# Row sums of softmax inverted by VectorE on 36 partitions and spread by DMAs, in place of selecting matmuls and Ln and Exp on ScalarE

## The chip, the cores and the metric

The kernel runs on the 8 cores of one Trainium2 chip. Each core computes half of one batch element (1024 of 2048 tokens, with two halo tokens for the convolution) and nothing is exchanged between cores. The metric is the device time of the slowest core in microseconds. A core has TensorE (PE, matmul), VectorE (DVE), ScalarE (ACT), GpSimd (POOL) and SyncE (SP); here POOL issues the loads of weights and SP nearly all other DMAs.

## The reference

One encoder layer: a projection feeds differential attention (8 heads, two softmaxes each) and a gated MLP with spatial mixing; an output projection, a gated MLP with a convolution, a gate with an extra embedding and a norm follow. The part around the change:

```python
s = jnp.einsum('bqhcd,bkhcd->bhcqk', qi, k).astype(jnp.float32) * scale   # c = 0, 1
pr = jax.nn.softmax(s, axis=-1)
a = pr[:, :, 0] - lam * pr[:, :, 1]
o = jnp.einsum('bhqk,bkhd->bqhd', a.astype(v.dtype), v)
...
o = rms_norm(o, g_subln) * (1.0 - lambda_init)       # per-head sub-layer norm
...
h = h + jnp.concatenate([attn_out, gmlp_out], axis=-1) @ w_out[i]
```

## The kernel before

All of a core's SBUF is one tensor (`big`) and all of PSUM another (`ps`, eight banks), cut by hand, so the profile names only these two. Each engine's program is written out by hand in one order and waits on semaphores that it names.

Attention is a loop of 768 steps. A **unit** is 32 steps: one block of NB = 342 queries and one head; there are 24 units (3 blocks by 8 heads), u = 0 to 23. A **step** is one key tile of 128 and one of the two softmaxes. At each step PE makes scores (keys on partitions, queries as 342 columns) into a ring of four banks, ACT takes the exponential of them into SBUF, and four steps later (LAG) PE multiplies by the values into bank 4 or 5. `hs` is the step within the unit. What belongs to unit u - 1 is finished while unit u runs.

The softmax is not normalised until the end. `row_sums` sums the exponentials over the keys: 16 narrow matmuls (32 columns of ones) after half the key tiles, at hs 19, and 16 at hs 4 of the next unit, into bank 6, in four groups of 32 partitions. In the kernel before:

- `split_rows` (DVE, hs 3) splits the four partial sums in bank 6 into three bf16 planes, by four operations on 128 x 342.
- `row_sum` (PE, hs 14 and 15) adds the partial sums of one softmax and spreads them over 128 partitions by one matmul with a selecting matrix `selw`; its result takes a bank of the ring.
- `row_log` (ACT, hs 14 and 15) takes Ln of it from PSUM, and `row_inverse` (ACT, hs 16) takes Exp(-x) of both, 684 columns: the reciprocals `LA`.
- `combine` (DVE, hs 18) multiplies both outputs `XO` by them, subtracts and squares; `split_square` (DVE, hs 24) splits the square into three bf16 planes.
- `sub_norm` (PE, hs 4 of the next unit, for unit u - 2) sums the squares over the partitions, `sub_log` and `sub_rstd` (ACT, hs 4 and 6) make the root, and `mixer_rows` (DVE, hs 10) writes the normalised output that the output projection reads.

Beside this, units 0 to 8 carry spatial mixing (`spatial`, bank 7), and from unit 9 the steps are filled with matmuls of the output projection (`fills`, 32 a unit). A projected tile is 16 matmuls into bank 7 (the last one into bank 4), and `project` on DVE adds the bank to the residual before the next tile may start. ACT squares a finished tile at steps 6 and 22 (`flush`), DVE adds the square (`add_square`); tiles that find no such step stand in `flush_end` after the loop. `rest` are the projection tiles after the loop, `last_tile` those of the third query block. SP loads the residual in pieces while attention runs.

Of the kernel before, what the change touches and what calls it, by code (L numbers as in the profile page):

```python
# [21 lines left out]
NB = 342  # L22
# [29 lines left out]
def build(known):  # L52
# [15 lines left out]
    sel_d = din("sel", [128, 2, 128])  # L68
    planes_d = din("planes", [128, 2])
# [12 lines left out]
    wpu_d = din("wpu", [128, 2, D])  # L82
    y_d = nc.dram_tensor("y", [16, 128, NOWN], F32, kind="ExternalOutput").ap()

    TOTAL = 225000 // 4
    with ExitStack() as es:
# [50 lines left out]
        selw = V(carve(512), BF16, 2, 128)  # L137
        planes = V(carve(32), F32, 8)[:, 0:2]
# [52 lines left out]
        XO = V(ZS, F32, 2, NB)  # L191
        OO = V(ZS + 2736, F32, NB)
        qz = [V(o, BF16, 2, NB) for o in (ZRO + 2052, carve(1376))]
        RM = V(ZR + 2 * 1368, F32, NB)
        LA = V(ZR, F32, 2, NB)
        RP = [V(ZRO + i * 684, BF16, NB) for i in range(3)]
        SP3 = [V(o, BF16, NB) for o in (ZH[5], ZH[5] + 684, ZH[6])]
# [72 lines left out]
        c_in = {n: sig("const_" + n) for n in ("gcols", "invf", "lamv", "gsub", "lncols", "cw", "wsT", "bias", "pT", "wpu", "sel", "planes")}  # L270
# [4 lines left out]
        hh_in = [sig("residual_halo%d" % i) for i in range(2)]  # L275
        y_out = [sig("y_stored%d" % i) for i in range(4)]
# [90 lines left out]
        assert at_ % 16 == 0 and at_ + 32 == len(proj), at_  # L367
        rest = [proj[at_:at_ + 16], proj[at_ + 16:at_ + 32]]
# [24 lines left out]
        def tensor_program(pe):  # L393
# [168 lines left out]
            def ring_free(item):  # L562
# [6 lines left out]
                elif before[0] == "row":  # L569
                    pe.wait_ge(*a_n.at(("ln",) + before[1:]))  # L570
                else:
                    pe.wait_ge(*a_n.at(("rm_ln", before[1])))
# [59 lines left out]

            def row_sum(u, c):
                ring_free(("row", u, c))
                if u == 0:
                    pe.wait_ge(*c_in["sel"].at(0))
                pe.wait_ge(*d_n.at(("s3", u)))
                mm(ps[:, ring_bank["row", u, c], 0:NB], selw[:, c, :], RP[2], True, True).then_inc(*pe_o.mark(("row", u, c)))

# [21 lines left out]
            for s in range(NSTEP + LAG):  # L661
# [20 lines left out]
                for item in behind(s):  # L682
                    if item[0] == "sub":
                        sub_norm(item[1])
                    else:
                        row_sum(item[1], item[2])
# [32 lines left out]
            for b, j, n in rest[0]:  # L719
                project(b, j, n)  # L720
            row_sum(23, 0)
            row_sum(23, 1)
            for b, j, n in rest[1]:
                project(b, j, n)
# [11 lines left out]
            def up_tile(f, w):  # L736
# [4 lines left out]
                else:  # L741
                    if f == 1:
                        pe.wait_ge(*a_n.at(("rm_ln", 23)))
# [115 lines left out]
        def scalar_program(ac):  # L859
# [1100 lines left out]
```

## Time and profile before

| | us |
|---|---|
| Median of 2 runs | 1924.84 (1924.47 to 1925.21) |
| The profiled execution, its own time | 1923.38 |
| Its span, core 0, the slowest | 1921.4 |
| Spans of the eight cores | 1913.9 to 1921.4 |
| Busy PE, DVE, ACT, POOL (page, share of the span) | 97%, 51%, 40%, 12% |

The profile is of one execution. Its spans count from a core's first instruction to its last. A busy time is the union of recorded operations; consecutive operations of one engine overlap in it, so that the spacing of their starts, and not the recorded length, tells what one of them costs an engine that has no idle time. Attention lasts from 443.5 to 810.9 us of the span; the output projection of the third block follows.

### The profile page before, as it was taken

How to read it: one execution, taken by the hardware profiler on the slowest of the kernel's cores; microseconds unless marked ns; L12 is line 12 of the kernel's file. 1: busy time of each engine (PE TensorE's matmuls, PEld its weight loads, DVE VectorE, ACT ScalarE, POOL GpSimd, SP SyncE). 2: the span in 40 equal slices, each digit the busy share in tenths (PEclk: the TensorE clock that was granted, in tenths of full speed). 3: DMA queues.
4: the chain of work that ended last, by engine and by line, in shares of the span. 5: the costliest groups of instructions: out<-in, count | busy, mean ns of one | idle time of the engine just before them, and what ended most of it. 6: DMA issues, size and time to landing. Idle time of an engine off the chain costs nothing.

```text
span 1921.4 us, 33997 instructions; the slowest of 8 cores (1913.9 to 1921.4 us)
## 1 busy us (share of the span) xinstructions
PE 1870.3 (97%) x11852; PEld 1092.7 (57%) x11908; DVE 979.9 (51%) x1335; ACT 769.9 (40%) x1454; POOL 230.6 (12%) x329
## 2 busy tenths in 40 slices
PE   5999999999999999999999999999999999999996
PEld 2444455655556666666666545666644666644665
DVE  2555231325765555546666422666621466644567
ACT  3632201008999999853222100222200122233665
POOL 5520000000000000010000000000000000001333
PEclk9999999999999999999999999999999999999998
DMA  9882062653005455574444444444444464444713
GB/s 225 195 185 45 2 120 49 110 84 74 31 18 109 90 97 100 96 145 76 76 75 73 76 76 77 77 78 78 74 72 83 78 107 74 71 75 83 121 46 131
DMA packets 62914, 170.67 MB, mean 89 GB/s; under 512 B 9120, under 2 KB 23840, under 8 KB 62624
## 3 DMA queue, kind: packets, MB, share of 16 engines
q0 software_dynamic: 35136, 125.65, 39.1%
q1 hardware_dynamic: 26320, 41.54, 8.0%
q8 instruction: 103, 1.69, 0.4%
q10 hardware_dynamic: 1296, 1.31, 0.2%
q14 instruction: 59, 0.48, 0.1%
HBM read 279.42 MB, written 8.39 MB: 150 GB/s over the span
## 4 chain that ended last, share of the span: by engine, by line
PE 92%; DMA 4%; DVE 1%; issue 1%; ACT 1%; SPq 0%; DVEq 0%; POOL 0%; ACTq 0%; POOLq 0%
PE ps L395 92%; DMA big<-xo 2%; DMA big<-xa 2%; DVE big L1155 1%; ACT big L861 1%; SPq L1759 0%; DVE big L1164 0%; SPq L1749 0%; POOL big L1691 0%; ACT L861 0%; DVEq L1854 0%; SPq L1742 0%; DVEq L1625 0%; DVEq L1624 0%; SPq L1747 0%
## 5 line engine op out<-in xcount | busy, mean ns | idle before, releaser
L395 PE MATMUL ps<-big 128*128 128x342 bf16 (+5 forms) x11852 | 1870.3, 324 | 39.4 <-DMA big<-wk 12.7
L395 PEld LDWEIGHTS ps<-big 128*128 128x128 bf16 (+1 forms) x11908 | 1092.7, 98 | 816.3 <-issue 91.5
L861 ACT ACTIVATE big<-big 128x1024 f32<-128x1024 f32 (+11 forms) x550 | 413.2, 779 | 866.7 <-DVE big L1155 677.1
L1155 DVE TENSOR_TENSOR big<-big 128x342 f32<-128x342 f32 (+10 forms) x398 | 285.5, 727 | 174.4 <-ACT big L861 149.6
L1158 DVE SCALAR_TENSOR_TENSOR big<-big 128x1024 f32<-128x1024 f32 (+3 forms) x252 | 272.0, 1080 | 150.6 <-ACT big L861 138.2
L1155 DVE TENSOR_TENSOR big<-ps,big 128x1026 f32<-128x1026 f32 (+6 forms) x247 | 202.0, 837 | 251.2 <-PE ps L395 234.0
L861 ACT ACTIVATE big<-ps 128x342 bf16<-128x342 f32 (+1 forms) x816 | 310.9, 514 | 7.3 <-PE ps L395 2.2
L1155 DVE TENSOR_TENSOR big<-big,ps 128x342 f32<-128x342 f32 (+1 forms) x96 | 82.8, 866 | 270.9 <-PE ps L395 270.9
L861 ACT ACTIVATE big<-ps,big 128x512 bf16<-128x512 f32 (+1 forms) x74 | 47.3, 641 | 215.1 <-PE ps L395 215.1
L1682 POOL DMA_DIRECT2D big<-wup x88 | 46.7, 530 | 543.3 <-PE ps L395 509.1
L1682 POOL DMA_DIRECT2D big<-wo x48 | 25.5, 532 | 410.2 <-PE ps L395 394.7
L1691 POOL TENSOR_SCALAR big<-big 128x512 bf16<-128x512 f32 x32 | 57.5, 1804 | 44.3 <-DMA big<-xa 23.1
L1682 POOL DMA_DIRECT2D big<-wdn x48 | 25.5, 531 | 290.1 <-PE ps L395 290.1
L1728 POOL TENSOR_TENSOR big<-big 128x384 f32<-128x384 f32 (+1 forms) x43 | 39.8, 927 | 84.4 <-ACT big L861 84.2
L861 ACT ACT_TABLE_LOAD x14 | 18.0, 1283 | 52.3 <-DVE big L1155 37.0
L1167 DVE CAST big<-big 128x342 bf16<-128x342 f32 (+2 forms) x82 | 31.4, 382 | 10.2 <-DMA big<-poso 3.5
L1342 DVE BATCH_NORM_STATS2 big<-big 128x6 f32<-128x512 bf16 x18 | 12.5, 694 | 45.2 <-ACT big L861 45.2
L1167 DVE COPY big<-ps 128x342 f32<-128x342 f32 x48 | 22.3, 506 | 2.4 <-PE ps L395 2.4
L1164 DVE TENSOR_SCALAR big<-big 128x1024 bf16<-128x1024 bf16 (+2 forms) x25 | 15.3, 639 | 5.2 <-ACT big L861 3.6
L1682 POOL DMA_DIRECT2D big<-wu x8 | 4.2, 539 | 98.6 <-PE ps L395 98.6
L1158 DVE SCALAR_TENSOR_TENSOR big<-big,ps 128x342 f32<-128x342 bf16 x24 | 13.7, 571 | 2.5
L1158 DVE SCALAR_TENSOR_TENSOR big<-ps,big 128x512 f32<-128x512 f32 (+1 forms) x24 | 14.1, 612 | 1.7 <-PE ps L395 1.6
(27 smaller groups left out, 77.6 us busy)
## 6 DMA issues: line engine op xcount, KB each, us to landing
big<-wup POOLq DMA_DIRECT2D x88, 512.0 KB, 6.1
big<-wo POOLq DMA_DIRECT2D x48, 512.0 KB, 6.2
big<-wdn POOLq DMA_DIRECT2D x32, 480.0 KB, 6.0
big<-xa SPq DMA_DIRECT2D x24, 512.0 KB, 7.5
big<-xo SPq DMA_DIRECT2D x16, 512.0 KB, 21.5
big<-wg POOLq DMA_DIRECT2D x16, 512.0 KB, 13.7
big<-wdn POOLq DMA_DIRECT2D x16, 448.0 KB, 5.6
y<-big SPq DMA_DIRECT2D x32, 192.0 KB, 2.0
```

Source lines behind the costliest of these rows:

```text
L395: return pe.matmul(out, lhsT=lhsT, rhs=rhs, start=start, stop=stop)
L861: return ac.activation(out=out, in_=in_, func=func, **kw)
L1155: return ve.tensor_tensor(out=out, in0=a, in1=b, op=op)
L1158: return ve.scalar_tensor_tensor(out=out, in0=a, scalar=s, in1=b, op0=op0, op1=op1)
L1164: return ve.tensor_scalar(out=out, in0=a, scalar1=s1, scalar2=s2, op0=op0, op1=op1)
L1167: return ve.tensor_copy(out=out, in_=a)
L1342: ve.bn_stats(out=bnst[:, t, half, :], in_=gel[:, t, half * 512:(half + 1) * 512]).then_inc(*d_g.mark(("stats", n)))
L1682: pl.dma_start(out=dst, in_=src).then_inc(*w_in[s].mark(n, 16))
L1691: pl.tensor_scalar(out=xg[:, k1, bk * 512:bk * 512 + 512], in0=XS[p % 8][:, 512:1024], scalar1=gcols[:, 0, k1:k1 + 1], scalar2=None, op0=A ...
L1728: pl.tensor_tensor(out=total, in0=total, in1=sqc[j % 2][:, 0:n], op=ALU.add).then_inc(*p_g.mark(("sum", bk, j)))
```

## The change

The row sums no longer go through PE and ACT. `take_rows` (DVE, hs 5) copies bank 6 to SBUF. SP moves the four partial rows of 342 to 36 partitions of 19 elements, one DMA for each pair of partial sums. `invert_rows` (DVE, hs 14) adds the two parts and takes the reciprocal on 36 x 19. SP stores the 684 reciprocals in DRAM, waits, and loads them back on all 128 partitions. `combine` and `split_square` move to hs 6 and 7 of the unit after, `sub_norm`, `sub_log`, `sub_rstd` and `mixer_rows` to hs 20, 20, 22 and 24 of it. DVE's spatial mixing stands 6 steps later in its order. The fill starts in unit 9 at step 22, which leaves three projection tiles (`rest`) after the loop where there were two. `XO` has two buffers. On SP, four DMAs and the waits between them now stand ahead of the residual load of the same unit, which before waited only for the exponential of step 12.

```diff
+        SUB_AT = 20
...
-            if hs == 4 and u >= 2:
+            if hs == SUB_AT and u >= 2:
                 return [("sub", u - 2)]
-            if hs in (14, 15) and u >= 1:
-                return [("row", u - 1, hs - 14)]
...
-        for s_ in range(9 * 32 + 6, NSTEP + 3):
+        for s_ in range(9 * 32 + 22, NSTEP + 3):
...
-        rest = [proj[at_:at_ + 16], proj[at_ + 16:at_ + 32]]
+        rest = [proj[at_ + 16 * i:at_ + 16 * i + 16] for i in range(3)]
...
-            def row_sum(u, c):
...
-                mm(ps[:, ring_bank["row", u, c], 0:NB], selw[:, c, :], RP[2], True, True).then_inc(*pe_o.mark(("row", u, c)))
...
-            def row_log(u, c):
...
-                act(LA[:, c, :], ps[:, ring_bank["row", u, c], 0:NB], AF.Ln).then_inc(*a_n.mark(("ln", u, c)))
-            def row_inverse(u):
-                ac.wait_ge(*a_n.at(("ln", u, 1)))
-                act(LA, LA, AF.Exp, scale=-1.0).then_inc(*a_n.mark(("inv", u)))
...
-            def split_rows(u):
+            def take_rows(u):
                 ve.wait_ge(*pe_o.at(("sum", 2 * u + 1)))
                 if u:
+                    ve.wait_ge(*parts_in.at(u - 1))
+                copy(LS, ps[:, 6, 0:NB]).then_inc(*d_n.mark(("ls", u)))
+
+            def invert_rows(u):
+                ve.wait_ge(*parts_in.at(u))
+                if u:
+                    ve.wait_ge(*inv_out.at(u - 1))
+                tt(inverse, parts[:, 0, :], parts[:, 1, :], ALU.add).then_inc(*d_n.mark(("l", u)))
+                ve.wait_ge(*d_n.at(("l", u)))
+                ve.reciprocal(out=inverse, in_=inverse).then_inc(*d_n.mark(("1/l", u)))
...
             def combine(u):
-                ve.wait_ge(*a_n.at(("inv", u)))
+                ve.wait_ge(*inv_in.at(u))
...
-                if u >= 1 and hs == 18:
-                    combine(u - 1)
-                if u >= 1 and hs == 24:
-                    split_square(u - 1)
+                if u >= 2 and hs == 6:
+                    combine(u - 2)
+                if u >= 2 and hs == 7:
+                    split_square(u - 2)
+                if u >= 1 and hs == 14:
+                    invert_rows(u - 1)
+                if u >= 2 and hs == SUB_AT + 4:
+                    mixer_rows(u - 2)
+                if u == 23 and hs == 27:
+                    combine(22)
+                if u == 23 and hs == 28:
+                    split_square(22)
...
+            def row_inverses(u):
+                sp.wait_ge(*d_n.at(("ls", u)))
+                for i in range(2):
+                    sp.dma_start(out=parts[:, i, :], in_=LS[64 * i:64 * i + 64:32, :]).then_inc(*parts_in.mark(u if i else None, 16))
+                sp.wait_ge(*d_n.at(("1/l", u)))
+                sp.dma_start(out=inv_d, in_=inverse).then_inc(*inv_out.mark(u, 16))
+                sp.wait_ge(*inv_out.at(u))
+                if u:
+                    sp.wait_ge(*d_n.at(("o", u - 1)))
+                sp.dma_start(out=LA.rearrange("p a b -> p (a b)"),
+                             in_=inv_d.rearrange("p i -> (p i)").unsqueeze(0).broadcast_to([128, 2 * NB])).then_inc(*inv_in.mark(u, 16))
```

**Place 1.** VectorE's order in unit 2, before. The first two rows read both attention outputs, the CAST and the three rows after it are `split_rows`, then come spatial mixing, the mixer row, the query copies and the first operation of `combine` (names in brackets are the semaphores that an instruction waits for).

```order
L1167 COPY big<-ps 128x342 [waits pe_attention_sums,dve_attention]
L1167 COPY big<-ps 128x342 [waits pe_attention_sums]
L1167 CAST big<-ps 128x342 [waits pe_attention_sums]
L1158 SCALAR_TENSOR_TENSOR big<-big,ps 128x342 [waits dve_attention]
L1167 CAST big<-big 128x342 [waits dve_attention]
L1158 SCALAR_TENSOR_TENSOR big<-big 128x342 [waits dve_attention]
L1158 SCALAR_TENSOR_TENSOR big<-ps,big 128x512 [waits pe_attention_sums,dve_mixing]
L1155 TENSOR_TENSOR big<-big 128x512 [waits dve_mixing]
L1158 SCALAR_TENSOR_TENSOR big<-big 128x342 [waits act_attention_norms]
L1167 COPY big<-big 64x342 [waits dve_attention,pe_scores]
L1167 COPY big<-big 64x342
L1155 TENSOR_TENSOR big<-big 128x342 [waits act_attention_norms,dve_attention]
```

The same place with the change, first up to the split of the square:

```order
L1132 COPY big<-ps 128x342 [waits pe_attention_sums] x2
L1132 COPY big<-ps 128x342 [waits pe_attention_sums,row_parts_moved]
L1120 TENSOR_TENSOR big<-big 128x342 [waits row_inverses_spread,dve_attention]
L1123 SCALAR_TENSOR_TENSOR big<-big 128x342
L1120 TENSOR_TENSOR big<-big 128x342 [waits dve_attention] x2
L1132 CAST big<-big 128x342 [waits dve_attention]
L1120 TENSOR_TENSOR big<-big 128x342 [waits dve_attention]
L1132 CAST big<-big 128x342 [waits dve_attention]
L1120 TENSOR_TENSOR big<-big 128x342 [waits dve_attention]
```

and from there to the end of the unit:

```order
L1132 COPY big<-big 64x342 [waits pe_scores]
L1132 COPY big<-big 64x342
L1123 SCALAR_TENSOR_TENSOR big<-ps,big 128x512 [waits pe_attention_sums,dve_mixing]
L1120 TENSOR_TENSOR big<-big 128x512 [waits dve_mixing]
L1120 TENSOR_TENSOR big<-big 36x19 [waits row_parts_moved,row_inverses_stored]
L1395 RECIPROCAL big<-big 36x19 [waits dve_attention]
L1123 SCALAR_TENSOR_TENSOR big<-big 128x342 [waits act_attention_norms]
L1123 SCALAR_TENSOR_TENSOR big<-ps,big 128x512 [waits dve_attention,pe_attention_sums,dve_mixing]
L1120 TENSOR_TENSOR big<-big 128x512 [waits dve_mixing]
```

One copy stands where `split_rows` stood, `combine` and the split stand ahead of the query copies and of spatial mixing and wait for the broadcast, and the two operations on 36 x 19 follow the spatial ones.

**Place 2.** TensorE from the last row-sum burst of the loop, before: the sub-norm of unit 22, one projection tile, the two selecting matmuls, and the other tile.

```order
L395 MATMUL ps<-big 32x342 x16
L395 MATMUL ps<-big 128x342 [waits act_exp,dve_attention]
L395 MATMUL ps<-big 128x342 x2
L395 MATMUL ps<-big 128x342 [waits weight_slot9,dve_residual,dve_mixing]
L395 MATMUL ps<-big 128x342 x15
L395 MATMUL ps<-big 128x342 [waits act_exp,dve_attention] x2
L395 MATMUL ps<-big 128x342 [waits weight_slot6,dve_attention,dve_mixing]
L395 MATMUL ps<-big 128x342 x15
L395 MATMUL ps<-big 128x342 [waits weight_slot1,dve_attention]
```

And with the change:

```order
L396 MATMUL ps<-big 32x342 x16
L396 MATMUL ps<-big 128x342 [waits act_exp,dve_attention]
L396 MATMUL ps<-big 128x342 x2
L396 MATMUL ps<-big 128x342 [waits weight_slot0,dve_residual,dve_mixing]
L396 MATMUL ps<-big 128x342 x15
L396 MATMUL ps<-big 128x342 [waits weight_slot9,dve_residual,dve_mixing]
L396 MATMUL ps<-big 128x342 x15
L396 MATMUL ps<-big 128x342 [waits weight_slot6,dve_attention,dve_mixing]
L396 MATMUL ps<-big 128x342 x15
L396 MATMUL ps<-big 128x342 [waits weight_slot1,dve_attention]
```

The two selecting matmuls are gone, and of three projection tiles the second waits for VectorE (`dve_residual`) to have read the bank of the first.

## Rows read from the trace of the kernel before

**Rows 1.** The page: span, and the granted clock of TensorE in 40 slices.

```profile
span 1921.4 us, 33997 instructions; the slowest of 8 cores (1913.9 to 1921.4 us)
...
PEclk9999999999999999999999999999999999999998
```

**Rows 2.** Stretches of core 0: start:end, length, busy time of each engine.

```profile
core 0: us, PE busy (x) PEld busy (x) DVE busy (x) ACT busy (x) POOL busy (x), PEclk, DMA share, GB/s
...
456.00:468.66 12.66, 12.55 (x107) 7.20 (x106) 8.59 (x18) 12.56 (x36) 0.00 (x0) 1.00 0.19 58
468.66:565.28 96.62, 96.00 (x769) 52.56 (x768) 71.38 (x151) 93.86 (x261) 0.00 (x0) 1.00 0.07 24
565.28:581.09 15.81, 15.81 (x130) 9.95 (x130) 8.32 (x19) 15.12 (x40) 0.54 (x1) 1.00 0.39 81
581.09:792.68 211.59, 211.59 (x1731) 133.25 (x1729) 122.79 (x272) 197.68 (x508) 16.97 (x32) 1.00 0.54 98
```

**Rows 3.** Timeline of ScalarE in unit 4: start, length, engine, operation, count.

```profile
498.75 0.55 ACT L861 ACTIVATE big<-ps,big 128x342 f32<-128x342 f32 x1 [0.39 <-PE ps L395]
499.20 0.79 ACT L861 ACTIVATE big<-ps 128x342 bf16<-128x342 f32 x2
499.87 0.50 ACT L861 ACTIVATE big<-big 128x342 f32<-128x342 f32 x1
500.25 4.28 ACT L861 ACTIVATE big<-ps 128x342 bf16<-128x342 f32 x12
504.28 0.90 ACT L861 ACTIVATE big<-big 128x684 f32<-128x684 f32 x1
504.95 7.19 ACT L861 ACTIVATE big<-ps 128x342 bf16<-128x342 f32 x20
```

**Rows 4.** Groups of ScalarE by form, 468.66 to 565.28: the sub-norm Ln.

```profile
L861 ACT ACTIVATE big<-ps,big 128x342 f32<-128x342 f32 x7 | 3.8, 547 | 2.7 <-PE ps L395 2.7
```

**Rows 5.** Groups of TensorE by form, 581.09 to 792.68.

```profile
L395 PE MATMUL ps<-big 128*128 128x342 bf16 x1315 | 195.8, 308 | 0.0
L395 PE MATMUL ps<-big 128*32 128x342 bf16 x416 | 19.9, 311 | 0.0
```

**Rows 6.** Timeline of all engines in units 4 and 5: VectorE and SyncE.

```profile
502.51 0.54 SPq L1811 DMA_DIRECT2D big<-xa  x1
...
505.35 0.52 DVE L1155 TENSOR_TENSOR big<-big 128x342 f32<-128x342 f32 x1 [2.05 <-ACT big L861]
...
507.51 0.74 DVE L1158 SCALAR_TENSOR_TENSOR big<-ps,big 128x512 f32<-128x512 f32 x1
...
508.97 0.33 DVE L1167 CAST big<-big 128x342 bf16<-128x342 f32 x1
...
510.90 0.93 DVE L1167 COPY big<-ps 128x342 f32<-128x342 f32 x2
...
512.09 0.51 DVE L1167 CAST big<-ps 128x342 bf16<-128x342 f32 x1 [0.26 <-PE ps L395]
...
513.83 0.57 DVE L1158 SCALAR_TENSOR_TENSOR big<-big 128x342 bf16<-128x342 bf16 x1
```

**Rows 7.** The whole run's DMA issues: size of each, median us to landing.

```profile
y<-big SPq DMA_DIRECT2D x32, 192.0 KB, 2.0
...
big<-xa SPq DMA_DIRECT2D x8, 340.0 KB, 4.3
```

**Rows 8.** DMA issues from 468 to 566, the same columns.

```profile
big<-xa SPq DMA_DIRECT2D x3, 512.0 KB, 3.9
```

**Rows 9.** Timeline of all engines after unit 23.

```profile
813.56 0.51 DVE L1155 TENSOR_TENSOR big<-big,ps 128x342 f32<-128x342 f32 x1 [0.28 <-PE ps L395]
...
829.12 0.52 DVE L1155 TENSOR_TENSOR big<-big 128x342 f32<-128x342 f32 x1 [0.75 <-ACT big L861]
...
830.39 0.52 DVE L1155 TENSOR_TENSOR big<-big 128x342 f32<-128x342 f32 x1 [0.75 <-ACT big L861]
...
831.47 25.54 PE L395 MATMUL ps<-big 128*128 128x342 bf16 x175 [0.54 <-DVE big L1155]
```

More of the change, by code:

```diff
@@ L190, in build @@
         NP = len(Pb)
-        XO = V(ZS, F32, 2, NB)
+        XO = [V(ZS, F32, 2, NB), V(ZRO, F32, 2, NB)]
         OO = V(ZS + 2736, F32, NB)
-        qz = [V(o, BF16, 2, NB) for o in (ZRO + 2052, carve(1376))]
+        qz = [V(o, BF16, 2, NB) for o in (ZRO + 2736, carve(1376))]
         RM = V(ZR + 2 * 1368, F32, NB)
         LA = V(ZR, F32, 2, NB)
-        RP = [V(ZRO + i * 684, BF16, NB) for i in range(3)]
-        SP3 = [V(o, BF16, NB) for o in (ZH[5], ZH[5] + 684, ZH[6])]
+        LS = V(ZH[6], F32, NB)
+        SP3 = [V(o, BF16, NB) for o in (ZH[5], ZH[5] + 684, ZS + 5472)]
         RS = V(ZH[7], F32, NB)
@@ L682, in tensor_program @@
                 for item in behind(s):
[L683 to L686, printed above, removed]
+                    sub_norm(item[1])
             def last_tile(m_, n0, n1):
@@ L718, in tensor_program @@
             sub_norm(22)
[L719 to L724, printed above, removed]
+            for tile in rest:
+                for b, j, n in tile:
+                    project(b, j, n)
             for m_ in range(4):
@@ L1020, in scalar_program @@
                 for item in behind(s):
-                    if item[0] == "sub":
-                        sub_log(item[1])
-                    else:
-                        row_log(item[1], item[2])
-                if u >= 2 and hs == 6:
+                    sub_log(item[1])
+                if u >= 2 and hs == SUB_AT + 2:
                     sub_rstd(u - 2)
-                if u >= 1 and hs == 16:
-                    row_inverse(u - 1)
                 if s in flush:
@@ L1460, in take_sums @@
                 ve.wait_ge(*pe_o.at(("o", u, c)))
-                if u and c == 0:
-                    ve.wait_ge(*d_n.at(("o", u - 1)))
-                copy(XO[:, c, :], ps[:, 4 + c, 0:NB]).then_inc(*d_n.mark(("xo", u, c)))
+                if u >= 2 and c == 0:
+                    ve.wait_ge(*d_n.at(("o", u - 2)))
+                copy(XO[u % 2][:, c, :], ps[:, 4 + c, 0:NB]).then_inc(*d_n.mark(("xo", u, c)))
             def project(b, j):
@@ L1537, in vector_program @@
             mixer_rows(22)
-            for b, j, n in rest[1]:
-                if n == 15:
-                    project(b, j)
+            invert_rows(23)
+            for tile in rest[1:]:
+                for b, j, n in tile:
+                    if n == 15:
+                        project(b, j)
             combine(23)
@@ L1834, in sync_program @@
             residual_halo(1)
-            sp.wait_ge(*pe_o.at(("sum", 47)))
+            row_inverses(23)
             residual_last(0)
@@ L1891, in make_in_maps @@
     lamv = rep(np.stack([sq("lambda_q1"), sq("lambda_k1"), sq("lambda_q2"), sq("lambda_k2")]))
-    row = np.arange(128)
-    sel = np.stack([((row % 32 < 3) & (row // 32 % 2 == c)).astype(np.float32) for c in range(2)], axis=1)
-    sel = ca(np.broadcast_to(sel[:, :, None], (128, 2, 128)))
-    planes = ca(-np.stack([(row % 32 > 0), (row % 32 > 1)], axis=1).astype(np.float32))
     invf = np.tile(np.repeat((500000.0 ** (-np.arange(0, 16, 2, dtype=np.float32) / 16)).astype(np.float32), 8), 2).reshape(128, 1)
```

82 lines of the change are left out of this document (29 added, 53 removed).

## The prediction

> **What bounds the kernel now.** The page first: one program of 1921.4 us on the slowest core, and TensorE (PE) at its full clock through almost all of it [rows 1]. The change touches attention and its seam into the output projection, so I read the table of stretches next [rows 2]. In it the reader should compare the length of a unit (one block of 342 queries by one head, 32 steps) between two regimes. Units 2 to 8, from 468.66 to 565.28, take 96.62 / 7 = 13.80 us each. Units 10 to 22, from 581.09 to 792.68, take 211.59 / 13 = 16.28 us each and carry 32 matmuls of the output projection. Both engines look busy in both, since operations overlap, so the spacing of starts has to decide.
>
> In units 2 to 8 ScalarE (ACT) sets the pace. Its starts [rows 3] come every (504.28 - 500.25) / 12 = 0.336 us, the two Ln of the row sums among them; the Exp over 684 columns holds the engine 504.95 - 504.28 = 0.67 us. Its work is 35 x 0.336 (32 exponentials, three Ln) + 0.67 + 0.38 (sub-norm Exp, 499.87 to 500.25) = 12.8 us, and about 1.0 us of the unit is waiting, the longest wait being that of the sub-norm Ln for PE [rows 3, 4]. In units 10 to 22 PE is gapless: 195.8 / 1315 = 0.149 us for a full matmul, and 19.9 / 26 = 0.765 us for each burst of 16 narrow row-sum matmuls [rows 5]; 101 x 0.149 + 2 x 0.765 = 16.6, within 2% of the 16.28 seen. ACT has 2 to 3 us to spare there.
>
> **Units 1 to 8.** The change takes from ACT two Ln and the Exp: 2 x 0.336 + 0.67 = 1.35 us a unit, all on the pace-setting engine. That is the upper bound, 12.45 us a unit. It will not come in full, because PE is close behind: 67 matmuls left x 0.149 + 2 x 0.765 + 8 short spatial ones at well under 0.1 = about 12.0 us. PE runs at most about 0.8 us ahead of ACT (four banks in the ring, less the latency of an exponential), and a row-sum burst of 0.765 us eats that lead. The bursts stand at steps 4 and 19. Today the one at 19 is cushioned by the Ln at 14 and 15 and the Exp at 16, in which PE refills the ring; afterwards nothing stands before it, and the sub-norm matmuls come right behind it at step 20. I put the new waits at 0.35 after step 4, 0.4 after step 19 and 0.3 at the sub-norm Ln, 1.05 in all. Today there is one, at the sub-norm Ln, of 0.6: 0.39 us of recorded idle [rows 3], 2.7 over the seven units [rows 4], and the 0.2 by which a start otherwise overlaps the operation before. So 0.45 us is given back. Bounds: 1.35 saved, or nothing if PE's bursts take it all. I take 0.9 for units 2 to 8 (7 x 0.9 = 6.3), nearer the upper end because PE's own 12.0 us leaves room, and 0.8 for unit 1. **Minus 7.1 us.**
>
> **Unit 9.** Sixteen projection matmuls leave it, since the fill starts at step 22 and not 6; with its two selecting matmuls that is 18 x 0.149 = 2.7 us of the 15.81 [rows 2]. Its first 22 steps then run at ACT's pace, so I take **minus 2.2**.
>
> **Units 10 to 23.** ACT's relief is worth nothing there. PE loses two selecting matmuls a unit: 14 x 2 x 0.149 = **minus 4.2 us**.
>
> **VectorE (DVE).** It loses four split operations (512.09 to 513.83 + 0.57 = 2.3 us a unit [rows 6]), gains one copy of 0.5 us and two tiny operations on 36 x 19. It is not the bound in either regime. What is new is order: combine and split of the squares now stand at steps 6 and 7, ahead of spatial mixing, and belong to the unit before. From the rows they last 2.2 us (505.35 to 507.51) and 1.9 us (508.97 to 510.90). The row sums are read 2.0 us into a unit (unit 5 starts at 468.66 + 3 x 13.80 = 510.06, the read at 512.09), then 0.5 + 2.2 + 1.9 and gaps: the split is done about 6.9 us in. PE wants it at step 20, after 20 x 0.336 and the waits of 0.75 ahead of it, 7.5 to 7.8 us in. That fits by 0.6 us or more.
>
> **The DMA loop.** Row sums go out by two small DMAs, reciprocals go to DRAM, and a broadcast of 342 KB comes back. VectorE waits at the reciprocal (behind it: mixer rows, spatial mixing, evictions that free PE's banks) and at combine (behind it: the split on which PE waits). On the SP queue the residual loads stand behind all of it, some 7 us later than now, but with units of slack. SP takes 0.54 us to issue one DMA [rows 6]. No row shows a small DMA of this shape. Store of 3 KB: nearest is 2.0 us for 192 KB to y [rows 7]. Broadcast: between that 2.0 and the 4.3 us of 340 KB of xa [rows 7]; 512 KB took 3.9 us in the calm stretch [rows 8], so 3.1. Round trip 2.0 + 0.1 + 3.1 = 5.2 us, bounds 4.1 and 8.7. From combine to the reciprocal VectorE needs 2.2 + 1.9 + 0.5 (query copies) + 1.5 (spatial, 507.51 to 508.97 [rows 6]) + 0.4 + gaps = 6.7 us. The loop is thus 6.7 + 5.2 = 11.9 us against a unit of 12.9: hidden, by 1.0 us. In units 9 to 23 (no spatial mixing, 16 us) it is hidden by 4 us. The first leg, row sums to 36 partitions, has 5 us in which to land and costs nothing.
>
> **The tail after unit 23.** Five items. (a) The 16 moved matmuls run here: 16 x 0.149 = +2.4. (b) Three projection tiles stand there and not two, and the first two share bank 7: PE waits for an eviction, 0.51 us [rows 9] plus the drain of the last matmul and two hops, about +0.9. (c) The last two selecting matmuls and their wait go: -0.5. (d) The combine of unit 22 moves to step 27 of unit 23. VectorE comes to it after the mixer row of unit 21, about 13.7 us into the unit, and its 2.2 + 1.9 us end at 17.9; PE is there after the unit's 16.0, four late value matmuls and a burst, 16.0 + 0.6 + 0.77 = 17.4: +0.5. (e) One tile more misses its slot for squaring, so there are four add-square rounds and not three after the last mixer row. One round takes 830.39 - 829.12 = 1.27 us, it is serial with ACT, and the eviction for which PE waits already today at 831.47 stands behind it [rows 9]: +1.3. Unit 23's own chain, counted from the sub-norm of unit 22: row sums read 1.9, first leg 2.5, reciprocal done at 5.0 behind an eviction and a mixer row, round trip 5.2, combine and split 4.1, so 14.3. PE arrives after three projection tiles (7.2), the 0.9, and four of 15 matmuls (8.9), at 17: covered by 2.7 us. **Plus 4.6 us.**
>
> **Sum.** -7.1 - 2.2 - 4.2 + 4.6 = -8.9 us. The profiled execution was 1923.38 us (span 1921.4 and 2.0 around it), 1.5 under the median of 1924.84; so 1914.5 on the profile and **1915.9 us** on the median.
>
> **A rule weighed.** A store of 192 KB took 2.0 us from issue to landing [rows 7], and DMA engines were busy 0.07 of units 2 to 8 [rows 2]. The Trainium skill (DMA: Bandwidth & Descriptors, Latency and other measured facts) says that access to HBM costs 0.2 us on average but 2 us at high load, and that this dominates a small DMA. If both legs through DRAM met the high load, an estimate from that page puts each leg at 4 us and the round trip at 8, which would be rival 1 below; the low share speaks against it.
>
> **Rivals.** (1) Slower: the round trip does not fit. Units 2 to 8 then last 6.7 + round trip. With 4.3 us for each leg (the xa row), 8.7 us: 15.4 us a unit, 1.6 more than now, 7 x 1.6 = +11.2; with unit 1, unit 9 and PE's gain (-7.2), the tail (+4.6) and 3.5 more for combine of unit 22 that comes late, +12: 1937 us. It overtakes the kernel before at a round trip of about 7.1 us. For it: two dependent DRAM trips, with 36 pieces of 76 bytes; against it: the 2.0 us row and idle DMA engines. (2) The relief does nothing: PE's bursts bind in units 1 to 8, and only -2.2 - 4.2 + 4.6 is left: 1923 us. For it, PE's own 12.0 us; against it, PE gets back 0.336 - 2 x 0.149 = 0.04 us of lead at each plain step. (3) All of the 1.35 comes (10.7 and not 7.1) and the tail's waits (b, d) hide: 1911 us.
>
> **Chances.** Forecast 0.70, rival 1 0.07, a round trip of 6.2 to 7.1 us that takes part of the gain (1918 to 1924) 0.06, rival 2 0.07, rival 3 0.10. The range for 8 in 10, with a run-to-run spread of 1 to 2 us: 1910 to 1922. A change of 2% (38 us) is about what a measurement of this kernel can tell from none; every case here lies inside that. Faster by over 2% would need four times my gain (0.005); slower by over 2% a round trip over 12 us or a wait on the SP queue that I do not see (0.015).
>
> **What would show it.** Units 2 to 8 at 12.4 to 13.2 us, with ACT waiting for PE after steps 4 and 19; units 10 to 22 at 16.0; combine never ended by a DMA in units 2 to 8, and the time from the store's issue to the broadcast's landing near 5.2 us; after unit 23 an eviction wait of 0.9 between the first two tiles, about 0.5 at the sub-norm of unit 22, and 1.8 (0.54 now) at the first eviction of the last block. I am wrong if combine waits for the broadcast, or if units 2 to 8 stay above 13.5 us.

## The result and the profile after

| | before | after |
|---|---|---|
| Median, us, both measured together | 1925.19 | 1944.74 |
| Ratio of the runs | | 1.0098, 95% interval 1.0065 to 1.0132 |
| Spans of the eight cores, us | 1913.9 to 1921.4 | 1925.9 to 1938.8 |

Medians are over all executions, while the ratios, here and below, leave out those in which the cores of one die ran at a lower clock and longer. The change costs some 19 us; the forecast was a gain of 9. The result lies outside the forecast's range (1910 to 1922), though forecast and result both lie within 2% of the kernel before.

From the page after (core 7, now the slowest): the clock, and the broadcasts (count, size, median us from issue to landing):

```profile
PEclk9999999999999999999999999999999999999998
...
big<-row_inverses SPq DMA_DIRECT2D x24, 342.0 KB, 5.7
```

The clock line looks as it did [rows 1], because a slice is 48 us. The stretches of core 0 answer [rows 2]: unit 1, units 2 to 8, unit 9, and units 10 to 16.

```profile
core 0: us, PE busy (x) PEld busy (x) DVE busy (x) ACT busy (x) POOL busy (x), PEclk, DMA share, GB/s
448.08:459.90 11.82, 11.82 (x106) 7.12 (x104) 5.08 (x11) 11.47 (x34) 0.00 (x0) 1.00 0.33 86
459.90:552.02 92.12, 89.95 (x754) 51.64 (x754) 64.40 (x141) 86.83 (x240) 0.00 (x0) 1.00 0.19 53
552.02:565.35 13.33, 13.33 (x111) 8.13 (x111) 6.52 (x16) 12.73 (x35) 0.00 (x0) 1.00 0.21 45
565.35:678.01 112.66, 112.66 (x919) 70.36 (x917) 57.23 (x139) 100.89 (x253) 7.40 (x14) 1.00 0.64 122
```

Every stretch is shorter than before: 11.82 against 12.66, 13.33 against 15.81, and 112.66 / 7 = 16.09 against 16.28 a unit. So the loss is not here, on this core. Means of eight cores in us, one execution of each kernel, worked out from the starts of the exponentials and the last matmul of each trace:

| stretch | before | after | x1 below | forecast | after - before |
|---|---|---|---|---|---|
| units 1 to 8 | 109.3 | 104.9 | 102.9 | -7.1 | -4.4 |
| unit 9 | 15.8 | 13.3 | 13.3 | -2.2 | -2.5 |
| units 10 to 23 | 227.9 | 228.9 | 229.5 | -4.2 | +1.0 |
| from the last exponential to the last matmul of 342 columns | 868.9 | 889.6 | 874.0 | +4.6 | +20.7 |

The last row is the loss. The metric is the slowest core: core 7's span grew from 1916.2 to 1938.8 us, of which 17.9 are this last stretch and 3.4 attention from unit 1 on. Core 0's span grew by 4.5 alone, because it began attention at 436.3 us in this execution and at 443.5 before, which the change does not touch; its last stretch grew by 21.5, and it shows the loss without other late broadcasts beside it. The timeline of all engines of core 0 through it, start and length in us, idle time before in brackets:

```profile
785.37 0.53 POOL L1657 DMA_DIRECT2D big<-wo  x1 [6.72 <-PE ps L396]
...
786.84 0.32 SPq L1800 DMA_DIRECT2D row_inverses<-big  x1
...
789.48 0.57 DVE L1123 SCALAR_TENSOR_TENSOR big<-big 128x342 bf16<-128x342 f32 x1
792.20 0.33 SPq L1804 DMA_DIRECT2D big<-row_inverses  x1
...
797.78 0.52 DVE L1120 TENSOR_TENSOR big<-big 128x342 f32<-128x342 f32 x1 [7.73 <-DMA big<-row_inverses]
...
802.36 5.57 PE L396 MATMUL ps<-big 128*128 128x342 bf16 x19 [8.46 <-DVE big L1120]
...
808.81 13.51 PE L396 MATMUL ps<-big 128*128 128x342 bf16 x92 [0.87 <-DVE big L1120]
...
809.90 0.32 SPq L1800 DMA_DIRECT2D row_inverses<-big  x1
...
813.74 0.34 SPq L1804 DMA_DIRECT2D big<-row_inverses  x1
...
814.17 16.43 SPq L1789 DMA_DIRECT2D big<-xa  x4
...
823.66 0.52 DVE L1120 TENSOR_TENSOR big<-big 128x342 f32<-128x342 f32 x1 [9.42 <-DMA big<-row_inverses]
...
828.25 7.61 PE L396 MATMUL ps<-big 128*128 128x342 bf16 x39 [5.92 <-DVE big L1120]
...
836.30 9.01 PE L396 MATMUL ps<-big 128*128 128x342 bf16 x61 [0.44 <-DVE big L1120]
```

Read it backwards from 802.36. The sub-norm of unit 22 waits 8.46 us for VectorE; VectorE's `combine` had waited 7.73 us for the broadcast; the broadcast was issued 5.4 us after the store it waits for (786.84 to 792.20), behind a 512 KB weight load that POOL issued at 785.37. Unit 23 repeats it: store 809.90, broadcast issued 3.8 us later, `combine` 9.9 us after that, beside four residual loads on the same queue and weight loads on POOL's, and PE waits 5.92 us. The windows of core 0 show a second price. The column before the DMA share is the granted clock:

```profile
core 0: us, PE busy (x) PEld busy (x) DVE busy (x) ACT busy (x) POOL busy (x), PEclk, DMA share, GB/s
793.90:797.80 3.90, 0.01 (x3) 0.00 (x0) 0.02 (x1) 0.00 (x0) 0.09 (x1) 1.00 0.67 152
797.80:802.36 4.56, 0.00 (x0) 0.03 (x1) 3.87 (x9) 0.00 (x0) 0.00 (x0) 0.50 0.32 66
802.36:808.00 5.64, 5.57 (x19) 2.67 (x19) 1.54 (x4) 4.43 (x7) 0.00 (x0) 0.50 0.01 1
...
825.10:828.25 3.15, 0.00 (x1) 0.03 (x2) 2.56 (x7) 0.00 (x0) 0.00 (x0) 0.50 0.21 74
828.25:832.00 3.75, 3.75 (x14) 2.00 (x15) 1.91 (x4) 1.42 (x3) 0.00 (x0) 0.51 0.27 79
```

In each long wait the grant falls from 2.4 to 1.2 GHz, and stays there when PE works again, for 5.64 and 3.75 us: half of that, 4.7 us, is lost. The tail of core 0 then adds up: 8.46 + 0.87 + 5.92 of waits, 4.7 of clock, 2.4 of moved matmuls, 22.4, against 890.4 - 868.9 = 21.5 measured.

Units 1 to 8 last 103.3 to 110.6 us, by core. Core 7, units 4 and 5, all engines:

```profile
502.43 0.32 SPq L1800 DMA_DIRECT2D row_inverses<-big  x1
...
504.08 0.34 SPq L1804 DMA_DIRECT2D big<-row_inverses  x1
...
504.46 0.62 SPq L1784 DMA_DIRECT2D big<-xa  x1
...
511.87 0.52 DVE L1120 TENSOR_TENSOR big<-big 128x342 f32<-128x342 f32 x1 [4.21 <-DMA big<-row_inverses]
...
516.45 3.76 PE L396 MATMUL ps<-big 128*128 128x342 bf16 x16 [3.35 <-DVE big L1132]
```

Here the broadcast took 7.6 us (504.08 to its landing) with two residual loads right behind it, and unit 5 took 17.4 us. On core 0 the same broadcast took 3.9 with the same two loads behind it, and units 2 to 5 took 12.9 to 13.0; why core 7's was longer isn't shown.

### The profile page after: what moved, and what is told of

Same layout as the page of the kernel before. It is cut to its first block, busy times and chain, and to the rows that moved or that the text cites. A ratio compares the mean times of both kernels' runs of the same rounds, so it can differ in the third digit from the quotient of the medians.

```text
span 1938.8 us, 33840 instructions; the slowest of 8 cores (1925.9 to 1938.8 us)
## 1 busy us (share of the span) xinstructions
PE 1868.0 (96%) x11860; PEld 1089.6 (56%) x11860; DVE 955.6 (49%) x1311; ACT 750.7 (39%) x1382; POOL 226.5 (12%) x328
## 4 chain that ended last, share of the span: by engine, by line
PE 84%; DMA 8%; DVE 4%; issue 2%; ACT 1%; SPq 1%; POOL 0%; DVEq 0%; ACTq 0%; POOLq 0%
PE ps L396 84%; DVE big L1120 2%; DMA big<-xo 2%; DMA big<-big 2%; DMA big<-row_inverses 2%; DMA big<-xa 1%; ACT big L846 1%; DMA row_inverses<-big 1%; DVE big L1132 1%; POOL big L1666 0%; DVE big L1123 0%; SPq L1733 0%; SPq L1798 0%; ACT L846 0%; SPq L1723 0%
## 5 line engine op out<-in xcount | busy, mean ns | idle before, releaser
L396 PEld LDWEIGHTS ps<-big 128*128 128x128 bf16 (+2 forms) x11860 | 1089.6, 98 | 837.3 <-issue 115.5
L846 ACT ACTIVATE big<-big 128x1024 f32<-128x1024 f32 (+10 forms) x526 | 393.4, 776 | 863.0 <-DVE big L1120 678.5
L1120 DVE TENSOR_TENSOR big<-big 128x342 f32<-128x342 f32 (+11 forms) x422 | 289.4, 699 | 224.7 <-ACT big L846 157.2
L1123 DVE SCALAR_TENSOR_TENSOR big<-big 128x1024 f32<-128x1024 f32 (+1 forms) x228 | 258.3, 1133 | 150.6 <-ACT big L846 140.7
L846 ACT ACTIVATE big<-ps 128x342 bf16<-128x342 f32 x768 | 303.3, 479 | 29.0 <-PE ps L396 19.8
L1132 DVE COPY big<-ps 128x342 f32<-128x342 f32 x72 | 34.1, 510 | 14.7 <-PE ps L396 14.7
L1132 DVE CAST big<-big 128x342 bf16<-128x342 f32 (+4 forms) x58 | 23.3, 402 | 10.5 <-DVE big L1120 4.4
L1129 DVE TENSOR_SCALAR big<-ps 128x512 f32<-128x512 f32 (+6 forms) x19 | 7.9, 435 | 10.6 <-PE ps L396 10.3
## 6 DMA issues: line engine op xcount, KB each, us to landing
big<-xo SPq DMA_DIRECT2D x16, 512.0 KB, 17.4
big<-wg POOLq DMA_DIRECT2D x16, 512.0 KB, 13.6
```

Of the source, the lines that this page charges most:

```text
L396: return pe.matmul(out, lhsT=lhsT, rhs=rhs, start=start, stop=stop)
L846: return ac.activation(out=out, in_=in_, func=func, **kw)
L1120: return ve.tensor_tensor(out=out, in0=a, in1=b, op=op)
L1123: return ve.scalar_tensor_tensor(out=out, in0=a, scalar=s, in1=b, op0=op0, op1=op1)
L1129: return ve.tensor_scalar(out=out, in0=a, scalar1=s1, scalar2=s2, op0=op0, op1=op1)
L1132: return ve.tensor_copy(out=out, in_=a)
```

## The experiments

Theory A: the broadcasts that land late, and the lower clock after the waits they cause, make the loss. Its rivals: the added tail work and the new order on PE and VectorE cost it; or the clock fell for another reason.

**x1: no wait for the inverses.** Combine reads its own inputs, so no inverse enters the output. Each store also waits for the broadcast before it, and the last broadcast is left out.

```diff
             def combine(u):
-                ve.wait_ge(*inv_in.at(u))
...
-                tt(OO, XO[u % 2][:, 0, :], LA[:, 0, :], ALU.mult)
+                tt(OO, XO[u % 2][:, 0, :], XO[u % 2][:, 1, :], ALU.mult)
```

> The changed kernel with all its small DMAs, but combine reads its own inputs in place of the reciprocals (the softmax is left unnormalised) and so waits for no DMA; only the broadcast of the last unit is left out. Theory A (the loss is the two waits of TensorE after the loop for what hangs on the broadcast, 8.8 and 6.2 us on core 0, and the half clock that follows them, 10.2 and 6.8 us long, 8.5 us lost): no stretch at half clock near 800 us, units 2 to 8 at 12.9 us, and a time of 1913 to 1918, some 10 us under the kernel before. Rival B (the added DMA traffic itself slows loads and engines): the time stays near 1940. Rival C (the clock falls at this place whatever TensorE waits for): the half-clock stretches stay, 1922 to 1926.

Measured 1920.95 us against 1923.62, ratio 0.9974 (0.9961 to 0.9988), which is 5 us less and not the 10 expected; the clock is full through the tail on all cores. TensorE of core 0 after unit 23:

```profile
799.17 3.02 PE L396 MATMUL ps<-big 128*128 128x342 bf16 x19 [0.99 <-DVE big L1121]
803.05 19.18 PE L396 MATMUL ps<-big 128*128 128x342 bf16 x131 [0.87 <-DVE big L1121]
824.04 25.54 PE L396 MATMUL ps<-big 128*128 128x342 bf16 x175 [1.81 <-DVE big L1121]
```

The waits are those of the forecast's items (d), (b) and (e), 1.0 for 0.5, 0.9 for 0.9, 1.8 for 1.8, and none at the sub-norm of unit 23. The tail costs +5.1 and not +20.7. So the order and the added work aren't the loss; the wait for the broadcast is. Units 10 to 23 stay long (229.5): with combine free, VectorE still waits for the first leg, 17.5 us in seven waits on core 0 between 690 and 797 us.

**x2: the kernel before with a delay.** Eighteen dependent copies on VectorE ahead of the split of unit 22.

```diff
+                if u == 22:
+                    for i in range(18):
+                        copy(RS, RM).then_inc(*d_n.mark(("pad", i)))
+                        ve.wait_ge(*d_n.at(("pad", i)))
```

> The kernel before with 18 copies on VectorE, each waiting for the last, ahead of the split of unit 22: 7 to 11 us of work that nothing needs, of which 2.6 us is covered. TensorE then waits 5 to 8 us at the sub-norm of unit 22, with no DMA in it. Theory A: the granted clock falls to a half for 7 to 10 us after that wait, and the kernel is slower by the wait and 3.5 to 5 us more, so 8 to 13 us over before. Rival C (the clock has nothing to do with the wait): slower by the wait alone, and full clock in the records.

Ratio 1.0033 (1.0019 to 1.0046), 5.6 us more and not 8 to 13. Stretches of core 0, the wait and what follows it, in the columns of the windows above:

```profile
806.33:812.11 5.78, 0.31 (x12) 0.03 (x1) 4.58 (x13) 0.00 (x0) 0.46 (x1) 0.98 0.58 102
812.11:815.00 2.89, 2.89 (x11) 1.55 (x12) 2.58 (x7) 1.04 (x2) 0.00 (x0) 0.50 0.60 217
```

A wait put in by hand (5.47 us by the timeline) has half the clock behind it, on all eight cores, in a kernel that has none of the change; the kernel before shows none there. The tail grew by 6.8 us in the mean, the wait and 1.4 more. The device time alone would not tell this from the wait without a clock; the records do. So the clock is a consequence of the wait. Its price is less than I expected, as I had counted half clock that falls inside the wait, where nothing is lost.

**x3: small weight loads.** The loads of the first 34 output weights move one eighth of their bytes.

```diff
+                if WO <= n < WO + 34:
+                    dst, src = dst[:, 0:256], src[:, 0:256]
```

> The changed kernel with the loads of output-projection weights for the first two query blocks cut to an eighth (64 KB and not 512 KB; stale weights are used). Theory D (the round trip is long because it meets these loads): the store leg goes from 5 us back to 1.4 in units 16 to 22, the broadcast from 4 to 7 us to under 4, TensorE waits nowhere in units 17 to 22 and under 3 us at the sub-norm of unit 22; time 1922 to 1930. Rival E (the trip is long by itself, loads or not): legs and time as they are, 1938 to 1941.

Its time is not compared, only its trace is read. DMA issues of core 0 from 566 to 680, after and then x3:

```profile
big<-wo POOLq DMA_DIRECT2D x15, 512.0 KB, 5.6
big<-row_inverses SPq DMA_DIRECT2D x7, 342.0 KB, 6.3
```

```profile
big<-row_inverses SPq DMA_DIRECT2D x7, 342.0 KB, 4.2
big<-wo POOLq DMA_DIRECT2D x14, 64.0 KB, 2.6
```

All cores together, medians in us worked out from the issues and landings of each trace (x7 is below; a unit here is the one whose sums are moved, while the next one runs):

| | after | x3 | x7 |
|---|---|---|---|
| store's issue to broadcast's issue, units 0 to 7 | 1.5 | 1.5 | 1.4 |
| the same, units 9 to 15 | 1.6 | 1.5 | 1.5 |
| the same, units 16 to 20 | 4.6 | 1.5 | 5.2 |
| broadcast's issue to landing, units 0 to 7 | 3.7 (3.2 to 7.6) | 3.9 | 2.1 |
| units 9 to 15 | 6.2 | 4.2 | 5.8 |
| units 16 to 20 | 5.4 | 3.6 | 3.3 |
| unit 23 | 10.4 | 10.4 | none |

With small weight loads both legs fall back to about what they are in the calm units, and units 10 to 23 take 225.4 us and not 228.9. So the weight loads of another queue stretch these transfers. From unit 21 on the loads are full again, and so are the legs and the tail's waits: the sub-norm of unit 22 still waits 5.9 to 7.9 us, where I had expected under 3. The tail itself was thus not run with small loads; that they stretch its legs too is argued from units 16 to 20.

The store leg shows that the order counts, and not how busy the DMA engines are. In units 9 to 15 it stays at 1.6 us, though their DMA share is 0.64 (units 10 to 16 above). Core 0, the sums of unit 13:

```profile
638.62 0.32 SPq L1800 DMA_DIRECT2D row_inverses<-big  x1
...
639.10 0.54 POOL L1657 DMA_DIRECT2D big<-wo  x1 [7.24 <-PE ps L396]
...
640.01 0.33 SPq L1804 DMA_DIRECT2D big<-row_inverses  x1
```

There POOL issues its load 0.3 to 0.9 us behind the store, on all cores, and the broadcast, issued after that load, is the leg that is long. For the sums of units 16 to 22 the load is issued 0.6 to 3.5 us ahead of the store, and the store leg takes 4.7. What turns the order round is the first leg. POOL issues one load 1.5 us ahead of it for units 9 to 15, and two within 1.5 us ahead of it for units 16 to 22. The first leg then lands late (x4 below times it), the reciprocal waits, and the store leaves 10.0 to 12.8 us into the unit and not 8.9. In x3, with the same order of issues, it leaves at 8.5 to 9.0 up to unit 20, ahead of the load.

**x7: a quarter of the broadcast**, x1 with 32 partitions and not 128.

> The kernel whose combine waits for no DMA, with the broadcast to 32 partitions and not 128 (86 KB and not 342 KB). Unnormalised as that one. If the broadcast's time goes by its size, it lands in 2.0 to 2.5 us in units 1 to 8, where it took 3.3 to 6.5 us in the changed kernel; if it is the trip to DRAM and the landing, 3.3 us or more stay. In units 9 to 23, under the weight loads, the same question: 4 to 7 us fall to under 3, or stay.

Here too only the trace is read. Against x1, which it differs from in the size alone, the broadcast takes 2.1 us for 4.4 in units 0 to 7: a quarter of the bytes, half of the time. In units 9 to 15, behind weight loads, 5.8 us remain of 6.5, so the size is not what makes it long there.

**x4: reciprocals early**, between combine and split, so that the round trip has 2 us more.

```diff
+                if u >= 1 and hs == 6:
+                    invert_rows(u - 1)
...
-                if u >= 1 and hs == 14:
-                    invert_rows(u - 1)
```

> The changed kernel with the reciprocal of unit u-1 between combine and split of unit u-2 and no longer at step 14: it leaves 2 to 2.5 us earlier, ahead of the weight load of step 18. Theory F (a loop: a late broadcast delays combine, combine delays the next reciprocal, whose store then meets the weight load): waits of TensorE in units 3 to 8 and 17 to 23 go, and most of the 8.8 us at the sub-norm of unit 22 with its half clock; that of unit 23 (6.2 us) stays. Time 1922 to 1928. Rival E: the trip is just as long from an earlier start, so 2 to 3 us less, 1936 to 1939.

Slower, where 1922 to 1928 was expected: 1972.01 us, ratio 1.0223 (1.0155 to 1.0291). Units 3 to 6 of core 7 are cured (12.9 us each), but units 17 to 22 take 20.1 to 21.4. Core 7 there:

```profile
708.50 1.05 POOL L1657 DMA_DIRECT2D big<-wo  x2 [13.73 <-PE ps L396]
...
709.39 1.51 SPq L1798 DMA_DIRECT2D big<-big  x2
...
716.70 0.17 DVE L1120 TENSOR_TENSOR big<-big 36x19 f32<-36x19 f32 x1 [5.24 <-DMA big<-big]
...
719.50 2.82 PE L396 MATMUL ps<-big 128*128 128x342 bf16 x11 [2.86 <-DVE big L1132]
```

The first leg, 2.7 KB of row sums issued 0.9 us behind two weight loads, took about 7.3 us, and the split and the query copies now stand behind its wait. PE idles 2.86 us and then has half the clock. My theory that an earlier reciprocal is free fell: the move takes from the first leg the time that it gives to the round trip.

As the reciprocal now always waits for the first leg, this run times that leg on all cores: 2.4 to 2.9 us in units 0 to 8, 3.4 to 5.7 in units 9 to 15, 5.9 to 7.9 in units 16 to 22.

**x5: the tail in another order.** Combine and split of unit 22 run after the loop, and its sub-norm comes behind the first tile of the last block; the five other last tiles and unit 23's combine shift too, and residual loads wait for the broadcast.

```diff
-            sub_norm(22)
...
+            last_tile(0, 0, 14)
+            sub_norm(22)
...
-                if u == 23 and hs == 27:
-                    combine(22)
...
+            combine(22)
+            split_square(22)
```

> The changed kernel with only the order after unit 23 changed: VectorE reads the sums of unit 23 and inverts its rows before the combine of unit 22, TensorE does the three projection tiles and 14 matmuls of the next before the sub-norm of unit 22, and 14 more before that of unit 23, and the last residual loads wait for the broadcast. Theory A (the loss is the two waits there and the half clock behind them): the wait for unit 22 (8.8 us) is covered by 9 us of matmuls, that for unit 23 (6.2) falls to 0 to 4, one half-clock stretch or none, so 12 to 20 us faster than the changed kernel: 1921 to 1929. Rival (the loss has spread over units 3 to 23): under 6 us faster, 1935 or more.

1941.14 us, ratio 1.0049 (1.0029 to 1.0069), half of the loss; 1921 to 1929 was expected. The tail costs 13.0 us in the mean of the cores where it had cost 20.7. TensorE of core 1:

```profile
834.95 5.08 PE L396 MATMUL ps<-big 128*128 128x342 bf16 x24 [3.47 <-DVE big L1123]
843.00 17.27 PE L396 MATMUL ps<-big 128*128 128x342 bf16 x118 [2.97 <-DVE big L1123]
```

More PE work ahead shortens the waits, but doesn't bound them: on core 7 they were 10.9 and 4.0 us.

**x8: the change where DMA is calm.** Units 0 to 7 take the DMAs, with the reciprocal between combine and split; units 8 to 23 and the tail are as before.

```diff
+        NEW = 8
+
+        def sub_at(u):
+            return 20 if u < NEW - 1 else 12 if u == NEW - 1 else 4
```

> A mixture: units 0 to 7, which are finished while ScalarE sets the pace, take the DMA path (with the reciprocal between combine and split), units 8 to 23 the selecting matmuls with Ln and Exp as before, the fill starts at step 6 as before, and the tail is that of the kernel before. Theory A: units 1 to 8 at 11.8 and 12.9 us as in the changed kernel, units 9 on and the tail as before, so 5.5 to 7 us faster than the kernel before, 1917 to 1919. Rival (on some cores the broadcast is late in units 3 to 8 too, up to 5 us in all on core 7 of the changed kernel): 0 to 3 us faster, 1921 to 1924.

1924.91 against 1927.57, ratio 0.9983 (0.9972 to 0.9994), faster than before by some 3 us, where 5.5 to 7 was expected. The tail is 868.9 us again on all cores, units 2 to 6 take 12.9, but unit 9 takes 20.8 on core 0:

```profile
561.43 18.83 PE L407 MATMUL ps<-big 128*128 128x342 bf16 x138 [3.32 <-DVE big L1164]
```

There, the sub-norm of unit 7 at step 12 waits for a split that stands behind `split_rows` of unit 8. All eight cores have this wait, 3.3 us. Unit 9 of core 0, then of core 3, in the columns of the windows above (the clock is 0.92 and 1.00):

```profile
552.66:573.45 20.79, 17.47 (x129) 10.44 (x129) 11.74 (x26) 15.39 (x39) 0.54 (x1) 0.92 0.26 60
```

```profile
558.49:577.83 19.34, 15.99 (x129) 9.77 (x129) 11.82 (x26) 15.06 (x40) 0.53 (x1) 1.00 0.29 65
```

On cores 0, 1 and 5 the clock fell behind the wait and the unit took 20.7 to 20.8 us; on the other five it did not, and the unit took 19.3 to 19.4. That is 1.4 us for the same wait.

**x9: the seam moved to unit 7**, ahead of the output projection. `combine` and the split of unit 6 come at steps 26 and 28 of unit 7. The edit against x8, in part:

```diff
-        NEW = 8
+        NEW = 6
...
-            return 20 if u < NEW - 1 else 12 if u == NEW - 1 else 4
+            return 20 if u < NEW else 4
```

> The mixed kernel with its seam moved from unit 9 to unit 7: units 0 to 5 take their inverses by the small DMAs, units 6 to 23 and the tail are as in the kernel before, and the combination and the split of unit 6 come at steps 26 and 28 of unit 7, behind the mixer rows of unit 5, ahead of the first output projection. Theory A, with the seam as a cost of its own: in the first mixed kernel the seam made unit 9 19.3 to 20.8 us long, 3.5 to 5.0 over the 15.8 of before. It is gone: unit 7 takes 12.9 to 14.0 us, unit 8 13.7 to 13.9, unit 9 15.8. Units 2 to 6 take 12.9 each (0.9 less than before, 4.5 in all) and unit 1 11.8 (0.8 less). 5.3 us less than before, ratio 0.9965 to 0.9980, and 1.5 to 3 us less than the first mixed kernel's 2.7 less. Rival G: what the mixed kernel gains does not depend on the units, since the eight cores wait for one another by transfers at the end or the throttle takes back what is won; then ratio 0.998 to 1.000 again, and with two units fewer a smaller gain than the first mixed kernel had.

1918.99 against 1925.89, ratio 0.9976 (0.9963 to 0.9989). Stretches of core 0 in the same columns: units 2 to 6, then 7, 8, 9.

```profile
460.32:524.78 64.46, 63.77 (x536) 36.71 (x536) 46.49 (x100) 62.03 (x171) 0.00 (x0) 1.00 0.21 62
524.78:539.12 14.34, 13.58 (x110) 7.48 (x110) 10.72 (x23) 13.74 (x39) 0.00 (x0) 1.00 0.01 2
539.12:554.68 15.56, 13.45 (x114) 7.53 (x113) 12.41 (x27) 13.57 (x38) 0.00 (x0) 1.00 0.01 2
554.68:570.47 15.79, 15.79 (x130) 9.94 (x130) 8.50 (x20) 15.10 (x40) 0.54 (x1) 1.00 0.36 79
```

Unit 9 is cured (15.8); the seam still costs 0.7 us in unit 7 (14.3 for 13.6 before) and 1.8 in unit 8, where I had expected none. Attention from unit 1 on is 350.0 us on core 0, 353.0 before. The best version measured is 0.24% under the kernel before; that it beats x8 isn't shown, as the intervals overlap.

## Why the prediction was wrong

**Units 1 to 8 (-7.1).** The step held where the broadcast was in time: units 2 to 5 at 12.9 to 13.0 us on core 0, for the forecast 12.9, and unit 1 at 11.82. ScalarE of core 0, unit 4, answers [rows 3]: the two Ln and the long Exp are gone and the sub-norm Ln remains.

```profile
494.23 0.55 ACT L846 ACTIVATE big<-ps,big 128x342 f32<-128x342 f32 x1
494.68 0.79 ACT L846 ACTIVATE big<-ps 128x342 bf16<-128x342 f32 x2
...
495.72 10.60 ACT L846 ACTIVATE big<-ps 128x342 bf16<-128x342 f32 x29
```

The starts of the exponentials in unit 4 show where ScalarE waits for PE: 0.4 us after step 4, 0.55 after step 19, 0.35 at the sub-norm Ln, and 0.2 more between, 1.5 in all for 1.05 forecast. Before, the wait at the sub-norm Ln was 1.0 by the same count, and not 0.6. The places were right. The 0.45 given back came out because both sums were some 0.4 short, which is luck.

What failed is "hidden, by 1.0 us". The median round trip in the calm units is 1.5 + 3.7 = 5.2. That is the forecast value, again by luck, as the store took 0.5 less and the broadcast 0.6 more than priced. Single broadcasts took up to 7.6 and single store legs 3.6, and a margin of 1.0 doesn't cover those (core 7, units 3 to 5). A second, smaller miss: unit 8 took 13.7 in x1, not 12.9. Together -4.4 measured, and -6.4 with no wait (x1). The -4.4 is of one execution: in x3, whose units 1 to 8 run the same program, it was -3.1.

**Unit 9 (-2.2).** Right: -2.5.

**Units 10 to 23 (-4.2).** TensorE by form, units 10 to 16, answers [rows 5]: 104.3 / 695 = 0.150, for 0.149 before.

```profile
L396 PE MATMUL ps<-big 128*128 128x342 bf16 x695 | 104.3, 308 | 0.0
```

Yet a unit fell from 16.27 to 16.09, by 0.18 and not 0.30, so the term was -2.5 even where nothing waits long. The starts of the matmuls show where the rest went. They come every 0.145 us, but in each of units 10 to 16, on all cores, one score matmul comes 0.27 us after the one ahead of it, and it waits for an exponential. That exponential stands right behind `sub_rstd` and the square of a finished tile, both now at step 22 (12.01 and 12.38 us into unit 12 of core 0). Two matmuls less, 0.29, and 0.13 of new wait make 0.16. So the term missed that ScalarE's work had moved as well. Why the same two operations cost nothing at step 6, where they stood together before, isn't shown. The other 3.5 us are late DMAs in units 17 to 23, of both legs: on core 0 from 690 to 792 us VectorE waits 6.3 us for broadcasts and 5.7 for row sums. In x3, where both are in time up to unit 20, units 10 to 23 gave -2.0. The term "hidden by 4 us" used the calm legs for a stretch in which weight loads stretched them: 4.6 + 5.4 us and not 5.2.

**First leg, "costs nothing".** Right in the calm units, where x4 times it at 2.4 to 2.9 us. Wrong under weight loads: 5.9 to 7.9 us in units 16 to 22 of x4, and 17.5 us of VectorE's waiting on core 0 in x1. A late first leg also makes the reciprocal late, and so puts the store behind the next weight load (x3).

**The tail (+4.6).** Without the DMA waits it was close: x1 shows 0.9 for (b), 1.0 for (d), and 1.8 us for the wait of (e), 1.3 more than before. With 2.4 for (a) and -0.5 for (c), which no run isolates, that is 5.1, and x1 measured +5.1. With the DMAs, item (d) is the step that failed. It timed VectorE's own order, and that was right: VectorE stood ready at 790.05, 13.9 us into the unit, for 13.7 forecast. It never asked when the broadcast lands. Even at 5.2 us after the store at 786.84 this would have been 792.0, 2 us late; it took 5.4 to the broadcast's issue and 5.0 more to 797.2. So 8.46 us of waiting stood where 0.5 was forecast. For unit 23 the cover of 2.7 us was spent on a round trip priced 5.2 that took 3.8 + 9.7, and 5.92 us stood where none was forecast. The lower clock behind both, 4.7 us, was in no term of the sum. 7.96 + 5.92 + 4.7 = 18.6 of the 21.5 - 4.6 = 16.9 missed on core 0; the 1.7 over are mostly (e), whose rounds here ran while PE did the matmuls behind the late sub-norm (0.44 us of waiting at 836.30 for 1.8).

**The rivals.** Rival 1 named the mechanism and the sign, and I gave it 0.07. Its place was wrong: it priced units 2 to 8 at +11.2, and the loss came in the tail. The low DMA share of the calm stretch [rows 2], which I held against it, was the wrong row; the stretch 581.09 to 792.68 shows 0.54 there. Even that share would not have told the store's leg, as the 1.6 us in units 9 to 15 show.

The rule weighed in the prediction belonged to this rival. The row of 2.0 us for a store [rows 7] held in the calm units, where the broadcast was issued 1.5 us after the store. Beside weight loads the two legs took 4.6 and 5.4 us, 10.0 in all. The Trainium skill (DMA: Bandwidth & Descriptors, Latency and other measured facts) says that HBM access costs 2 us at high load and dominates a small DMA; the traces agree that a loaded chip makes these legs longer, and they go beyond 2 us. My estimate of 8 for the round trip does not follow from that figure, since 4 us a leg counts the access beside a fixed cost of which it is the main part; that it lies near the 10.0 is luck. And load alone is not the condition, as the store took 1.6 us in units 9 to 15 and 4.6 in units 16 to 20.

## What to carry to other kernels

A transfer on the critical path is priced by what other queues issue just ahead of it (the 512 KB loads here), for every leg, and by its worst cases, since one late landing in 24 stops TensorE. Where a chain is moved past a loop's end, check each arrival there anew, the DMA's as well as the engine's own order. Such a change can still be had where DMA is calm: here for six units of 24, 0.24%.

## What the runs showed of the hardware

TensorE's grant fell from 2.4 to 1.2 GHz in or right behind 16 of 17 waits of 3.3 to 8.7 us in attention and after it, and stood there for 3.0 to 5.8 us of the work that followed (the kernel after, all cores). In x2 it fell behind the wait of 5.47 us on all eight cores. Shorter waits go either way. One of 3.3 us in x8 had it on three cores of eight, and in the kernel after core 6 had none behind 3.63 us. In x4, where PE waits once in each of units 17 to 22 and once in unit 23, 44 of 55 waits of 1.5 to 3.3 us had it; in x1, with one or two waits a core of 1.6 to 2.3 us from unit 9 on, none had it.

A DMA of 2.7 KB is not fast by being small: from the store to the next issue it took 1.5 us in calm units and 1.6 with a 512 KB load of another queue issued 0.3 to 0.9 us behind it, but 4.7 with such a load issued 0.6 to 3.5 us ahead of it. The broadcast to 128 partitions, 342 KB, took 3.7 us in calm units and 6.2 behind a weight load, and 10.4 beside weight loads and four residual loads.
